# A second place for the first gate half of odd experts in a mixture-of-experts layer

**Profile.** How to read it: one execution, slowest core, us unless ns; L and a number is a source line. 1 busy time by engine, 2 the same in 40 slices (tenths; PEclk the granted TensorE clock), 3 DMA queues, 4 the chain that set the end, 5 groups by cost and what they waited for, 6 DMA issues and landing times.

```text
span 1326.3 us, 14254 instructions
## 1 busy us (share of the span) xinstructions
PE 1279.6 (96%) x5761; PEld 550.7 (42%) x5761; DVE 414.8 (31%) x675; ACT 245.6 (19%) x437; POOL 35.0 (3%) x52
## 2 busy tenths in 40 slices
PE   6999999999999999999999999999999999999986
PEld 5666667755333333333333333333333333333342
DVE  5589944424312122221212121221212212121324
ACT  4455341102111101111010111101011010100033
POOL 3011210010000000000000000000000000000000
PEclk9999999999899999999999999999999999999998
DMA  9333253194699999999999999999999999999931
GB/s 288 124 99 124 70 152 133 34 347 166 258 400 429 428 427 429 429 429 428 427 429 429 428 428 427 428 428 428 429 428 428 427 430 429 427 428 427 430 147 40
DMA packets 61835, 448.36 MB, mean 338 GB/s; under 512 B 5036, under 2 KB 32528, under 8 KB 36976
## 3 DMA queue, kind: packets, MB, share of 16 engines
q1 hardware_dynamic: 60992, 446.84, 82.1%
q0 software_dynamic: 816, 1.15, 0.4%
HBM read 444.13 MB, written 3.84 MB: 338 GB/s over the span
## 4 chain that ended last, share of the span: by engine, by line
PE 77%; DMA 13%; DVE 8%; issue 1%; ACT 1%; DVEq 0%; ACTq 0%; SPq 0%
PE bank L1631 41%; DMA ring<-in_w_up 13%; PE bank L1310 7%; PE bank L1599 5%; PE bank L1642 5%; PE bank L1540 3%; PE bank L1424 2%; PE bank L1719 2%; PE bank L1656 2%; PE bank L1647 1%; PE bank L1606 1%; PE bank L1663 1%; PE bank L1288 1%; PE bank L1582 1%; PE bank L1444 1%
## 5 line engine op out<-in xcount | busy, mean ns | idle before, releaser
L1631 PE MATMUL bank<-ring,hnT 128*64 128x512 f32 x3072 | 675.1, 594 | 11.0 <-DMA ring<-in_w_up 11.0
L1631 PEld LDWEIGHTS bank<-ring,hnT 128*64 128x64 f32 x3072 | 215.1, 137 | 454.7 <-issue 431.0
L1310 PE MATMUL bank<-hnT,ring 128*128 128x320 f32 x576 | 168.5, 443 | 1.2 <-DVE hnT L798 1.2
L1184 DVE TENSOR_SCALAR zT<-bank 128x512 f32<-128x512 f32 x32 | 22.1, 692 | 430.4 <-PE bank L1631 430.4
L1310 PEld LDWEIGHTS bank<-hnT,ring 128*128 128x128 f32 x576 | 107.3, 193 | 46.3 <-issue 5.9
L1599 PE MATMUL bank<-xkv,zT 128*64 128x512 f32 x396 | 93.2, 607 | 0.0
L1186 DVE TENSOR_SCALAR zT<-bank 128x512 f32<-128x512 f32 x32 | 22.1, 692 | 211.3 <-PE bank L1631 211.3
L718 ACT ACTIVATE att<-bank 64x512 f32<-64x512 f32 x64 | 37.9, 592 | 245.5 <-PE bank L1631 244.7
L1198 DVE TENSOR_TENSOR zT<-zT,bank 128x512 f32<-128x512 f32 x85 | 58.5, 688 | 63.0 <-PE bank L1642 42.2
L689 ACT ACTIVATE hnT<-bank 128x512 f32<-128x512 f32 x33 | 19.7, 597 | 279.0 <-PE bank L1599 279.0
L1642 PE MATMUL bank<-att,zT 128*128 128x512 f32 x136 | 66.1, 618 | 1.3 <-ACT att L718 1.3
(11 more groups left out here) (379 smaller groups left out, 834.5 us busy)
## 6 DMA issues: line engine op xcount, KB each, us to landing
ring<-in_w_up SPq DMA_DIRECT2D x64, 2048.0 KB, 22.5
ring<-in_w_gate SPq DMA_DIRECT2D x64, 2048.0 KB, 19.5
ring<-in_w_down SPq DMA_DIRECT2D x64, 2048.0 KB, 18.7
ring<-in_w_in SPq DMA_DIRECT2D x18, 1024.0 KB, 5.8
ring<-in_w_out SPq DMA_DIRECT2D x4, 1024.0 KB, 9.6
ring<-in_w_ple_gate SPq DMA_DIRECT2D x2, 2048.0 KB, 21.2
ring<-in_w_ssm_up SPq DMA_DIRECT2D x2, 1024.0 KB, 4.8
ring<-in_state_ml_c SPq DMA_DIRECT2D x4, 512.0 KB, 6.0
```

What stands on the lines that cost most here:

```text
L1184: V.tensor_scalar(mg, bank[0][:, :], LIMIT, None, ALU.min).then_inc(g_ready, 1)
L1310: last = mm_(bank[z_bank(n)][:, 0:NT], wz[:, k, half * P:half * P + P], hn3[:, k, :], start=k == 0, stop=k == KD - 1)
L1631: last = mm_(dst[64 * hf:64 * hf + 64, :], srcT[:, (k % 4) * P + 64 * (k // 4):(k % 4) * P + 64 * (k // 4) + 64], w3(s, 2, D)[:, k % 2, 51 ...
```

**Starting point.**

| | us |
|---|---|
| median of 3 runs | 1328.12 |
| lowest and highest of them | 1327.06, 1331.21 |
| the profiled execution, its own time | 1328.18 |
| its span, first to last instruction | 1326.3 |

**Task.**

```python
logits = xt @ w_router + b_router
top_val, top_idx = lax.top_k(logits, TOP_K)          # 4 of 32 experts
top_w = jax.nn.softmax(top_val, axis=-1)
...
g = jnp.minimum(xb @ w_gate[e] + b_gate[e], 7.0)      # each weight matrix 1024 x 1024
u = jnp.clip(xb @ w_up[e] + b_up[e], -7.0, 7.0)
y = (g * jax.nn.sigmoid(1.702 * g) * (u + 1.0)) @ w_down[e] + b_down[e]
```

**Modification.** G0 of every odd expert no longer goes to slots 0 and 1, but to a place of 2 MB outside the ring, in four pieces of 512 KB: a new tile `odd0`, columns 1024 to 2047 of `zT`, 1024 columns of `cst` from the constant `tloc` on, and columns 5632 to 6655 of `zT`. The pieces lie in storage that is no longer read once the router stage is over (the last of them held `p_tok`, read by the transposes that `pTt_done` counts). For that the constants are ordered anew, `att` gets 128 columns fewer, and `mg`, `ms`, `mu`, `pproj[1]` and the router's tables move up by 256 columns. Each piece is one weight row of 4 KB in each partition, at a step of 16 KB in HBM.

SP issues the four pieces for expert 1 ahead of the loop, the fourth after a wait on `pTt_done`. Its loop now covers two experts and begins with G1; G0 of the expert after next is issued behind D1, into the place that the expert before it has left. All other loads, their order and the waits ahead of them are the same; an extra expert and w_ple_gate go to slots 0 and 1 as before. TensorE's `project` reads the four pieces for an odd expert's G0 and waits for one semaphore that counts all four.

```diff
-for _name, _n in (("ident", P), ("ones", P), ("triu", P), ("slot", SLOTS), ("tloc", NT), ("amask", 448),
-                  ("seqm", NB), ("half", 2), ("par", 2), ("npar", 2), ("imask", NI), ("start", NT),
-                  ("sel", H * P), ("hot", NE + 2), ("pidx", 1), ("halfpi", 1)):
+for _name, _n in (("ident", P), ("ones", P), ("triu", P), ("slot", SLOTS), ("hot", NE + 2), ("pidx", 1), ("halfpi", 1),
+                  ("tloc", NT), ("amask", 448), ("seqm", NB), ("half", 2), ("par", 2), ("npar", 2), ("imask", NI),
+                  ("start", NT), ("sel", H * P)):
...
-        att = sb("att", [P, 1664])
+        att = sb("att", [P, 1536])
+        odd0 = sb("odd0", [P, D])
...
+        odd_rows = (odd0[:, :], zz(D, D), c("tloc", D), zz(5632, D))
-        mg, ms, mu = (zz(6400 + 512 * n, 512) for n in range(3))
-        m0_ = 28 * NT
+        mg, ms, mu = (zz(6656 + 512 * n, 512) for n in range(3))
+        m0_ = 28 * NT + 256
...
-            def load_pass(e, n):
-                for s in range(0, RING, 2):
+            def half_of(e, s, ahead=0):
+                return wexp[s // 4][ahead:][bass.ds(e, 1), s % 4 // 2].rearrange("a p i n -> (a p) i n")
+
+            def load_pass(e, n, first=0, ahead=0):
+                for s in range(first, RING, 2):
                     wait_read(sp, s, n)
-                    sp.dma_start(w4(s), wexp[s // 4][bass.ds(e, 1), s % 4 // 2].rearrange("a p i n -> (a p) i n")).then_inc(slot_full[s], 16)
-
-            with sp.Fori(1, NE) as p:
-                load_pass(p, p)
+                    sp.dma_start(w4(s), half_of(e, s, ahead)).then_inc(slot_full[s], 16)
+
+            def load_odd(e, rows_, ahead=0):
+                for i in rows_:
+                    sp.dma_start(odd_rows[i], half_of(e, 0, ahead)[:, i]).then_inc(slot_full[1], 16)
+
+            load_odd(1, (0, 1, 2))
+            sp.wait_ge(pTt_done, 2)
+            load_odd(1, (3,))
+            with sp.Fori(0, NE - 3, 2) as e:
+                load_pass(e, e + 1, 2, 1)
+                wait_read(sp, 0, e + 1)
+                sp.dma_start(w4(0), half_of(e, 0, 2)).then_inc(slot_full[0], 16)
+                load_pass(e, e + 2, 2, 2)
+                wait_read(sp, 0, e + 2)
+                load_odd(e, range(4), 3)
+            load_pass(NE - 1, NE - 1, 2)
...
-            def project(n, s0, srcT, dst, done, biased):
+            def project(n, s0, srcT, dst, done, biased, filled=None):
+                odd = filled is None and s0 == 0
                 for k in range(KD):
                     s = s0 + k // 2
-                    if k % 4 == 0:
+                    if odd and k == 0:
+                        pe.wait_ge(slot_full[1], n * 32 + 16 * USED0[1] + 32)
+                    elif k == 0 and s0 == 0:
+                        pe.wait_ge(slot_full[0], filled * 16 + 16 * (USED0[0] + 1))
+                    elif k % 4 == 0:
                         pe.wait_ge(slot_full[s], n * 16 + 16 * (USED0[s] + 1))
                     for hf in range(2):
                         last = mm_(dst[64 * hf:64 * hf + 64, :], srcT[:, (k % 4) * P + 64 * (k // 4):(k % 4) * P + 64 * (k // 4) + 64],
-                                   w3(s, 2, D)[:, k % 2, 512 * hf:512 * hf + 512], start=not biased and k == 0, stop=k == KD - 1)
+                                   (odd_rows[k] if odd and k < 4 else w3(s, 2, D)[:, k % 2])[:, 512 * hf:512 * hf + 512],
+                                   start=not biased and k == 0, stop=k == KD - 1)
...
-                gate_up(e0, e0 + 1)
+                gate_up(e0, e0 + 1, p)
```

More of the change, by code:

```diff
@@ L83, in c @@
             a, b = CONST[name]
-            return cst[:, a:b]
+            return cst[:, a:a + n if n else b]
         def Z(n, m=1):
@@ L187, in hybrid_step @@
         xs, xsT, hT, hb = (hnT[:, 512 * n:512 * n + 512] for n in range(4))
-        pproj = [CT[:, :].rearrange("p a j q -> p (a j q)"), zz(6400 + 1536, D), BT[:, :].rearrange("p a j q -> p (a j q)")]
+        pproj = [CT[:, :].rearrange("p a j q -> p (a j q)"), zz(6656 + 1536, D), BT[:, :].rearrange("p a j q -> p (a j q)")]
         gfin = ring[:, 8 * SW:8 * SW + D]
@@ L1648, in scatter_last, with gate_up @@
                 last.then_inc(sc_done, 1)
-            def gate_up(n, picked):
+            def gate_up(n, picked, filled=None):
                 pe.wait_ge(xsT_ready, picked)
@@ L1656, in gate_up @@
                         mm_(bank[b][64 * hf:64 * hf + 64, :], onehot[r, :], btab[r, 512 * hf:512 * hf + 512], start=True, stop=False)
-                project(n, 0, xsT, bank[0], g_done, True)
+                project(n, 0, xsT, bank[0], g_done, True, filled)
                 project(n, 4, xsT, bank[1], u_done, True)
@@ L1698, in _ @@
                     gather_T(q + (NE + 1))
-                    gate_up(q + NE, q + (NE + 2))
+                    gate_up(q + NE, q + (NE + 2), q + NR)
                     weights_T(q + (NR + 1))
@@ L1716, in ple_gate @@
                         if n == 0 and k % 4 == 0:
-                            pe.wait_ge(slot_full[k // 2], extra * 16 + 16 * (USED0[k // 2] + NE + 1))
+                            pe.wait_ge(slot_full[k // 2], extra * 16 + 16 * (USED0[k // 2] + (NE if k else NR) + 1))
                         for hf in token_halves(n):
```

**Effect.** Run time stayed within half a per cent, up by 0.22%.

| | before | changed |
|---|---|---|
| median, us (20 runs of each) | 1327.24 | 1329.89 |
| lowest and highest, us | 1325.53, 1331.36 | 1327.85, 1334.09 |
| profiled execution: own time, span, us | 1328.18, 1326.3 | 1331.67, 1329.8 |

The ratio is 1.0022 [1.0014, 1.0029], that is 2.65 us by the medians: the same by the prediction's bound of 0.3%, although the interval leaves out 1. The forecast was 1330.7.

The account below looks back on a forecast made before the run. The prediction took the kernel as bound by the unbroken transfer stream from 368.5 us, its bytes and rate. No gain from the early load plus 14 x 0.18 = 2.5 us on 1328.18 gave 1330.7 us, range 1326 to 1338.

Parts of the forecast that it names:

- the prediction's bound of 0.3%: Whole kernel: about 4.0 us can be told from no change; faster is below 1324.1 us, slower above 1332.1.
- The early pieces cost nothing and win nothing: Ahead of the loop: expert 1's pieces fill about 4.9 us of 11 us of idle transfers; cost nothing, gain 0.
- The stream starts with D0 of expert 1, which waits for TensorE: Loop start: unbroken transfers begin at 368.5 us, once TensorE has read D0 of expert 0, whatever was loaded before.
- The second gap: Idle transfers just before D0 of expert 1 at 368.5 us: 3.4 us long instead of 1.6.
- 14 piece loads at 0.18 us: In the loop, G0 of experts 3, 5, ... 29 with 4 KB rows: 0.18 us more each, 2.5 us, all on the path.
- The w_out stretch of 413 GB/s: Two w_out loads with 4 KB rows, 199 to 204 us: their rate gave 5.08 us a load against 4.90.
- The last wait: TensorE's last wait for w_up, U1 of expert 30: at 1223.38 us before, about 1226 forecast.
- Rival A: Loop start: the 2 MB fetched early move the whole stream forward by 4.9 us, to 1323.3; chance 0.08.
- Rival B: In the loop: piece loads run nearer 348 than 413 GB/s, 15.8 us more at 348, 1344 us; chance 0.09.
- Rival C: In the loop: each DMA brings a pause the queue does not hide, 38 us more, 1366 us; chance 0.02.
- Rival D: Whole kernel: the pieces cost nothing and nothing is gained, 1328.2 us; chance 0.09.
- SP, TensorE's changed address and the moved tiles at zero: In the loop: SP's three more issues a pair are covered, TensorE's other address and same-shaped moved tiles taken as 0.

Follow-up runs that it names:

- e2_no_early: Changed kernel, but expert 1's four pieces wait until G0 of expert 0 has been read: 1331.47 us against 1327.35 for the kernel before, ratio 1.0026.
- e3_gate_first: Changed kernel, with G0 of experts 2, 3 and 4 issued ahead of G1 of the expert before each: 1327.76 us against 1327.35 before, ratio 1.0005.
- e11_gate_first_again: Second run of e3_gate_first, the changed kernel with three gate loads issued sooner: 1328.15 us against 1327.95 for the kernel before, ratio 1.0000.
- e1_pieces_in_ring: Changed kernel, but odd experts' G0 pieces go to the ring's old slots in the old order, nothing early: 1330.13 us against 1327.35 before, ratio 1.0021.
- e5_all_two_4k: Kernel before, with all weights of experts 1 to 31 loaded as two DMAs of 4 KB rows a load: 1372.52 us against 1326.94, ratio 1.0334.
- e4_all_four_4k: Kernel before, with all weights of experts 1 to 31 loaded as four DMAs of 4 KB rows a load: 1370.20 us against 1326.94, ratio 1.0322.
- e8: Kernel before, with all weights of experts 1 to 31 loaded as two DMAs of 8 KB rows a load: 1341.66 us against 1326.94, ratio 1.0098.
- e6: Changed kernel, second place used for experts 1 and 3 only, gate loads issued sooner, TensorE's first two pairs written out: 1319.82 us against 1327.35 before, ratio 0.9950.
- e7: Changed kernel, second place used for expert 1 only, G0 of expert 2 issued sooner, TensorE's first pair written out: 1324.07 us against 1326.94 before, ratio 0.9972.
- e9: Kernel before, with only TensorE's first pair of experts written out ahead of its loop: 1325.48 us against 1327.95, ratio 0.9981.
- e10: Changed kernel, with only TensorE's first pair of experts written out ahead of its loop: 1328.70 us, ratio 1.0009 against the kernel before.
- e12: Second run of e6, the second place used for experts 1 and 3 only: 1320.49 us against 1327.95 for the kernel before, ratio 0.9945.

**Why the prediction was right, point by point.**

**The time.** 1330.7 was forecast, 1329.89 measured; each from its own before, +2.5 and +2.65 us.

**The early pieces cost nothing and win nothing.** Shown. They have landed before 343 us, and without them (e2_no_early) the loop is as long, 884.60 against 884.48.

**The stream starts with D0 of expert 1, which waits for TensorE.** Shown: D0's issue stands 25.71 or 25.72 us behind the head in three kernels, whatever was loaded ahead of it. That G0 of expert 2 is kept out of the gap by SP's order alone was an argument in the prediction; e3_gate_first and e11_gate_first_again show it, since the same loads issued sooner shorten the loop by 4.4 us. The start was forecast at 368.5; it came some 0.8 us later, with this execution's head.

**The second gap.** 3.4 us were forecast; the table by stretch shows it all but empty from 367 to 369 us; with its edges in the neighbouring half microseconds it is about 2.8.

**14 piece loads at 0.18 us.** The right mechanism, the size a little low. The loop gives 3.02 / 14 = 0.216 us, the kernels that load everything in this form 0.226, the pairs (58.98 - 58.73) 0.25 with their rounding. The pairs thus end just under the 59.0 us, and the rate of 426 just under the 427 GB/s, that the prediction had set as marks. The w_out stretch of 413 GB/s, from which the price was taken, was too kind: over a whole loop of 4 KB rows the rate is 409. The last wait was forecast at about 1226 and came at 1227.22, of which 0.82 is the head and 0.5 this term.

**Rival A**, the lead kept, fell with the gap. Its variant, lead and dearer pieces that cancel, fell with e1_pieces_in_ring. **Rival B**, 348 GB/s, is far from the 409 measured; the distance that a row leaves out shows no price. **Rival C**, a pause for each DMA, fell with e5_all_two_4k: half the DMAs of e4_all_four_4k, the same pair. The rule of the Trainium skill ("SBUF — State Buffer", section Summary: rules for kernel authors) to issue one DMA rather than several is good advice here only in so far as one DMA has the longer rows. **Rival D**, no cost, is excluded by the interval of the ratio and by the loop.

**SP, TensorE's changed address and the moved tiles at zero.** 14 loads at the 0.226 us of e4_all_four_4k, where none of the three is changed but SP's issues, make 3.16 us, and the loop has grown by 3.02. Nothing is left for them.

On the price of a row the Trainium skill has a rule by which one could have worked it out: "DMA: Bandwidth & Descriptors", section Why small descriptors are slow (HBM only), counts about 3 cycles for each packet beside one cycle for 32 bytes. With a row a packet, as the pages' counts show, that is an estimated 4 x 131 against 515 cycles, 1.7% or 0.085 us a load, and 0.028 us for rows of 8 KB. The runs agree with its ratio of three to one and show 2.6 times its size (0.226 and 0.075 us).

**What to carry to other kernels.**

A place for early data makes a kernel sooner only if the stream behind it starts sooner: look for the next load in the same in-order queue that waits for an engine, and issue ahead of it what is already free to go. Use the extra place while it makes the lead and no longer, and in a stretch that is full of transfers keep the rows long, for here cutting a load into more DMAs was free and cutting its rows was not. Where a few microseconds are at stake, compare the stretch that the edit touches, since code that merely becomes longer moved the end of this program by 3.6 us.

**What was not expected of the hardware.**

**TensorE's idle stretch behind its loop.** The wait ahead of the transposes is in the profiles of all nine kernels whose TensorE program has no pair written out (before, changed, e1 to e5, e8, e11: 2.40 to 2.74 us), and in none of the five that have one or two (e6, e7, e9, e10, e12). The tail is 101.7 to 103.3 us in the former, leaving out e4 and e5, whose last wait for w_up comes later, and 99.3 in the latter. The clock does not always follow: in e1_pieces_in_ring the transposes behind the wait took 2.20 us, and its tail is the shortest of the former.

The wait goes with a fetch of TensorE's instructions. The trace has these fetches as blocks of 16 KB on a queue of their own, q8. In the kernel before, from 33 to 355 us, one comes for every 103 to 153 of TensorE's matmuls, and while its second loop repeats none comes for 433 us, until 1274.64. TensorE's last matmul ahead of the wait ends at 1273.65 + 1.08 = 1274.73. The view of the queues from 1274.6 to 1274.8 us has it, and in e9_before_pair_out from 1270 to 1271 (blocks, MB, share of the 16 engines):

```profile
q8 instruction: 1, 0.02, 30.0%
```

```profile
q8 instruction: 1, 0.02, 6.3%
```

In all nine kernels with the wait a block starts within 0.1 us of the wait's start. In the other five none does: in e7, e9 and e10 it comes 5 to 6 us ahead of the transposes (at 1270.56 in e9_before_pair_out), in a wait of 1.31 us for ScalarE that the kernel before has too, and in e6 and e12 only as the transposes begin or run. The block itself takes 0.96 us in the kernel before; what fills the rest of the 2.41 us is not shown. This agrees with the Trainium skill ("Runtime: NRT & Kernel Launch", section Instruction fetch mechanics), which says that a taken branch to a place outside the fetched window waits for its fetch. That it is the branch that asks for the block is not shown here.

**The head scatters, the loop does not.** The head lies between 340.60 (e12_two_uses_again) and 344.74 us (e8_all_two_8k). Of the two kernels that were profiled twice, the heads differ by 1.3 and 2.2 us from one execution to the next, the loops by less than 0.1 and the tails by 0.0 and 0.3. In these two most of the scatter is made before the loop begins.
